# One transformer layer in fp32 on one NeuronCore: the last chunk's attention tiles move from the third to the second feed-forward phase, and the third chunk's gate and up go by Strassen's method too

## The chip, the core and the metric

The kernel runs on one core of a Trainium2 chip. The metric is the device time of one execution in microseconds (us), lower is better. The engines are PE (TensorE, the matmuls), PEld (its weight loads), DVE (VectorE), ACT (ScalarE), POOL (GpSimd) and SP (SyncE), which here issues nearly all DMAs in one queue, in program order.

## The reference, cut to what matters

One layer of a hybrid model works on 2048 prompt tokens and 64 sample tokens (8 sequences of 8), model width 1024, feed-forward width 2816, all in fp32:

```python
hn = rmsnorm(x, w_pre_mix)
z = hn @ w_in                       # gated linear attention, window attention, gates
mix = concat([o_gla, o_window]) @ w_out
h = x + rmsnorm(mix, w_post_mix)
f = rmsnorm(h, w_pre_ffn)
f = (silu(f @ w_gate) * (f @ w_up)) @ w_down
h = h + rmsnorm(f, w_post_ffn)
h = h + sigmoid(h @ w_ple_gate) * (p @ w_ple_proj)
```

Between `z` and `mix` stand a gated linear recurrence with a state and a window attention with sinks; the sample tokens use a cached state and cached keys and values.

## The kernel before

**Chunks and phases.** The prompt is cut into 4 chunks of 512 tokens; the last chunk (c = 3, "wide") has the 64 sample tokens too, 576 columns. Features lie on the partitions, tokens on the free axis. For each chunk there is a phase `z` (input projection), `out` (output projection M), `ffn` (F: gate, up, down) and `ple` (P: the last gate). Their order is the list `PHASES`: z0, z1, out0, z2, ffn0, out1, ple0, z3, ffn1, out2, ple1, ffn2, out3, ple2, ffn3, ple3. A phase is a list of units; a unit is one weight block of 128 x 1024 and, for 512 tokens, 24 matmuls.

**Split products.** Each fp32 operand is held as a high and a low part (`wh`, `wl` for weights; `bh`/`bl`, `dh`/`dl`, `gh`/`gl` for activations) of type fp32r, and a product is three matmuls: wh x high, wh x low, wl x high. The first chunk's phases read the raw weights, split them and store the halves to DRAM (`whd`, `wld`); later phases load the halves into one of three slots.

**One order for all engines.** Each unit is cut into parts (`PARTS`, 2, and 4 in z1). `beside(kind, c, part, step)` hangs a step of other work after a part: norms, splits, gates, the attention tiles, loads. Every engine walks the same list of units and parts and does its own share; SP does too, so a wait of SP holds the DMAs behind it. Weights of unit n are issued at unit n - 3 or one after the unit that held the slot before.

**Attention tiles.** The 128-token tiles of a chunk (4 a chunk, 16 steps each), the 4 sample tiles (10 steps) and the `head` steps that follow lie beside the dense phases: chunk 0 in z1 (one step a part), chunk 1 in ffn0, chunk 2 in ffn1 (1.9 parts a step), chunk 3 with the samples in ffn2 (1.1 parts a step). They write `mixO`, which the O split of the next `out` phase reads.

**Strassen's method in ffn3.** Gate and up of two feature blocks (a pair j of 11) and two token halves are a 2 x 2 block product; it takes 7 products instead of 8 (`PRODUCTS`, order 1, 2, 6, 7, 5, 4, 3). Each is a unit of kind "s": 24 matmuls of half the tokens (288 columns), line 2374. The seven token sums (`token_sum`, `tokens_step`, tiles `tok`) are built once from the normalised `mixO` in the last units of ple2 and the first of ffn3. Weight sums are made anew for each pair: `load_quarter` (the "qload" step) brings four raw quarters, `weight_sums` adds them on DVE, `make` splits them on ACT and DVE; products 1, 2 and 4 load stored halves. `part_copy` (ACT) and `part_add` (DVE) take each product out of PSUM into `res2`; `tanh_pair`, `silu_pair` and `late_pair` make the down operand of the pair. The down units ("dn") stay ordinary.

Of the kernel before, what the change touches and what calls it, by code (L numbers as in the profile page):

```python
# [126 lines left out]
def phase_units(kind, c):  # L127
# [62 lines left out]
PARTS = [4 if (u.kind, u.c) == ("z", 1) else 2 for u in UNITS]  # L190
# [14 lines left out]
for _n, _u in enumerate(UNITS):  # L205
# [87 lines left out]
SPLITS = ["X0", "X1", "O0", "X2", "F0", "O1", "P0", "X3", "F1", "O2", "P1", "F2", "O3", "P2", "P3"]  # L293
# [29 lines left out]
def embedding_norm(kind, c, name):  # L323
# [12 lines left out]
TOKEN_STEPS = [[1], [2], [3], [], [6], [7], [5], [4]]  # L336
RAW_ORDER = ["11", "22", "21", "12"]
# [30 lines left out]
def o_split(c):  # L368

    early = 0 if c == 0 else KM - 2 if wide(c) else KM  # L370
    for i in range(0, early, 2):
        beside("ffn", c - 1, 2 * len(FFN) - 4 + i // 2, "sp", f"O{c}", OUT_K[i:i + 2])
    if early < KM:
        beside("out", c, 0, "sp", f"O{c}", OUT_K[early:])


def schedule():
# [45 lines left out]
    assert t <= 2 * len(FFN), t  # L423
# [3 lines left out]
    for w in RAW_ORDER:  # L427
        beside("out", 3, 0, "qload", 0, w)
    norm_steps("out", 3, "P2", 1, 4, 8, sp=True)
    beside("out", 3, 6, "sums", 0, 0)  # L430
    beside("out", 3, 7, "sums", 0, 1)
    beside("out", 3, 7, "sums", 0, 2)
# [54 lines left out]
def build(nc, A, O):  # L487
    ctx = ExitStack()
    with ctx:
# [31 lines left out]
        tab = nc.alloc_sbuf_tensor_at("tab", [P, 2, WIDE], f32, offset=ta_at)  # L521
# [36 lines left out]
        def put(region, offset, name, shape, dt=f32, over=0):  # L558
# [20 lines left out]
        piece = 4 * HW * 4  # L579
        places = [("B", i * piece) for i in range(11)] + [("R", 2 * n_), ("R", 2 * n_ + piece)]  # L580
        pieces = [put(r_, o, f"tok{i}", [P, 4, HW], f32r, over=SZ["C"] if r_ == "B" else 0)
                  for i, (r_, o) in enumerate(places)]
        pieces.append(nc.alloc_sbuf_tensor_at("tok13", [P, 4, HW], f32r, offset=sq_at))
        tok = {p: (pieces[2 * i], pieces[2 * i + 1]) for i, p in enumerate((1, 2, 3, 6, 7, 5, 4))}
        res2 = [put("R", w_, "res2_0", [P, 2, 2, WIDE]),
                nc.alloc_sbuf_tensor_at("res2_1", [P, 2, 2, WIDE], f32, offset=mixF_at)]
        q_odd = {"11": ssq_at, "22": start["R"] + w_ + 4 * WIDE * 4, "21": mixF_at + 4 * WIDE * 4,
                 "12": start["O"] + 3 * KP * WIDE * 4}
        q_raw = [{w: nc.alloc_sbuf_tensor_at(f"q_raw{w}_{i}", [P, 2, KM * P // 2], f32, offset=o) for w, o in q.items()}
                 for i, q in enumerate((q_even, q_odd))]  # L590
        t2 = nc.alloc_sbuf_tensor_at("t2", [P, 4, HW], f32, offset=sq_at)
        gh_end = nc.alloc_sbuf_tensor_at("gh_end", [P, 2, WIDE], f32r, offset=mixF_at)
        gl_end = nc.alloc_sbuf_tensor_at("gl_end", [P, 2, WIDE], f32r, offset=mixF_at + 2 * WIDE * 4)
# [65 lines left out]

        zd = nc.dram_tensor("zd", [P, ZN, SEQ], f32).ap()  # L660
# [19 lines left out]
        def pair_bank(j, other):  # L680

            return (j + 1 + PLAIN[GROUP[("dn", 3, 0, 0)]] + other) % 2

        def pair_acc(j, other):

            b = pair_bank(j, other)
            return ps[:, 4 + 2 * b:6 + 2 * b, 0:HW]

        def quarter(m, n):

            return mixO[:, 4 * m:4 * m + 4, HW * n:HW * n + HW]

        def res_quarter(j, m, n):

            return res2[j % 2][:, :, m, HW * n:HW * n + HW]

        def fast_g(j):

            return (gh_end, gl_end, slice(0, 2)) if j == PAIRS - 1 else (gh3, gl3, slice(2 * j % 4, 2 * j % 4 + 2))
# [221 lines left out]
        def _(sp):  # L921

            def load_weights(n):
# [19 lines left out]
                if UNITS[n].kind == "s":  # L943
                    j, p = UNITS[n].w[1:]
# [27 lines left out]
            def load_quarter(j, where):  # L972
# [1890 lines left out]
```

## Time and profile before

| what | us |
|---|---|
| runs (three) | 2721.07, 2723.37, 2726.5; median 2723.37 |
| profiled execution, its own time | 2730.03 |
| its span, first to last instruction | 2728.2 |
| PE busy | 2655.7 |
| DVE busy | 1362.9 |
| ACT busy | 943.4 |
| mean granted clock of TensorE | 0.991 |

A phase is read by cutting the span where its first matmul starts and the next phase's does. PE's matmuls overlap in the profile, so that the distance from one start to the next is the time of one, not its duration. "Busy" of PE says little; waits of PE stand in brackets in the timeline.

### The profile page before, as it was taken

Reading aid. Unit: us, or ns where it says so; the run is one execution under the profiler, and the core shown is the slowest. Engines: PE = TensorE matmul, PEld = TensorE weight load, DVE = VectorE, ACT = ScalarE, POOL = GpSimd, SP = SyncE. Lnnn points to the kernel's source line nnn. Section 1 sums busy time; section 2 is a strip of 40 time slices with the busy share of each in tenths; the row PEclk is TensorE's granted clock in tenths of the full one; section 3 lists DMA queues with packets and bytes.
Section 4 is the critical chain, followed back from the end, with each engine's and each line's share of the span. In section 5 each row is a group of like instructions: output and inputs, shape, how many; then the busy total and the mean of one; then the engine's idle time right before and its main releaser. Section 6 shows DMA issues by size and latency. Waiting matters only on the chain.

```text
span 2728.2 us, 38657 instructions
## 1 busy us (share of the span) xinstructions
PE 2655.7 (97%) x15096; PEld 2217.9 (81%) x15096; DVE 1362.9 (50%) x2246; ACT 943.4 (35%) x1777; POOL 197.7 (7%) x384
## 2 busy tenths in 40 slices
PE   6999999999999989999999999999999998999998
PEld 4777777777787769987778777777777888999998
DVE  5455553655565664033433557444224667455544
ACT  4345532443334443123222343433112344323222
POOL 0032000111010000011110001111000000000000
PEclk9999999999999999999999999999999999999999
DMA  7865577877777696655544577444445675555454
GB/s 254 312 227 185 193 286 250 272 248 249 252 243 248 233 356 196 222 186 181 176 157 169 191 248 262 162 170 158 157 142 198 229 272 181 186 185 185 163 189 143
DMA packets 226118, 580.89 MB, mean 213 GB/s; under 512 B 25856, under 2 KB 64640, under 8 KB 225536
## 3 DMA queue, kind: packets, MB, share of 16 engines
q1 hardware_dynamic: 225296, 576.31, 61.0%
q8 instruction: 121, 1.98, 0.3%
q0 software_dynamic: 640, 2.10, 0.2%
q14 instruction: 61, 0.50, 0.1%
HBM read 431.85 MB, written 147.65 MB: 212 GB/s over the span
## 4 chain that ended last, share of the span: by engine, by line
PE 87%; DVE 5%; ACT 2%; DMA 2%; issue 2%; SPq 1%; POOL 0%; DVEq 0%; ACTq 0%; POOLq 0%
PE ps L2429 49%; PE ps L2292 20%; PE ps L2374 9%; PE ps L2514 2%; PE ps L2534 1%; PE ps L2596 1%; PE ps L2634 1%; DMA wh<-whd 1%; PE ps L2618 1%; PE ps L2623 1%; DMA wld<-wl 1%; PE ps L2462 1%; DVE wl L1782 0%; DVE ssq L1936 0%; ACT wh L1328 0%
## 5 line engine op out<-in xcount | busy, mean ns | idle before, releaser
L2429 PE MATMUL ps<-bh,wh 128*128 128x512 f32 (+1 forms) x1008 | 366.7, 381 | 3.3 <-ACT ta L1367 1.3
L2429 PE MATMUL ps<-bl,wh 128*128 128x512 f32 (+1 forms) x1008 | 361.6, 376 | 0.0
L2429 PE MATMUL ps<-bh,wl 128*128 128x512 f32 (+1 forms) x1008 | 361.2, 375 | 0.0
L2429 PE MATMUL ps<-gh,wh 128*128 128x512 f32 (+1 forms) x848 | 283.1, 365 | 7.2 <-issue 3.3
L2429 PE MATMUL ps<-gl,wh 128*128 128x512 f32 (+1 forms) x848 | 278.7, 359 | 0.0
L2429 PE MATMUL ps<-gh,wl 128*128 128x512 f32 (+1 forms) x848 | 278.4, 359 | 0.0
L2374 PE MATMUL ps<-tok,wh 128*128 128x288 f32 x1232 | 250.6, 299 | 8.8 <-issue 5.2
L2429 PEld LDWEIGHTS ps<-bh,wh 128*128 128x128 f32 x1008 | 184.5, 189 | 44.1 <-issue 8.4
L1809 DVE TENSOR_TENSOR mixF<-mixF,ps 128x512 f32<-128x512 f32 (+1 forms) x160 | 112.2, 703 | 213.6 <-PE ps L2429 213.4
L2429 PEld LDWEIGHTS ps<-bh,wl 128*128 128x128 f32 x1008 | 185.0, 189 | 35.9
L2429 PEld LDWEIGHTS ps<-bl,wh 128*128 128x128 f32 x1008 | 185.1, 189 | 33.5
L2374 PEld LDWEIGHTS ps<-tok,wh 128*128 128x128 f32 x1232 | 201.1, 191 | 10.2 <-issue 10.2
L1782 DVE TENSOR_TENSOR wl<-w_raw,wh 128x1024 fp32r<-128x1024 f32 x102 | 125.4, 1230 | 153.1 <-ACT wh L1328 153.0
L1799 DVE SCALAR_TENSOR_TENSOR tb<-ta,ps 128x512 f32<-128x512 f32 x66 | 45.3, 687 | 282.1 <-ACT ta L1350 282.1
L2374 PE MATMUL ps<-tok,wl 128*128 128x288 f32 x616 | 183.7, 298 | 0.0
L2429 PEld LDWEIGHTS ps<-gh,wh 128*128 128x128 f32 x848 | 151.9, 189 | 38.9 <-issue 6.5
L2292 PE MATMUL ps<-bh,wh 128*128 128x512 f32 (+1 forms) x640 | 166.6, 399 | 8.8 <-ACT bh L1514 4.7
L2429 PEld LDWEIGHTS ps<-gh,wl 128*128 128x128 f32 x848 | 152.2, 190 | 23.8
L2429 PEld LDWEIGHTS ps<-gl,wh 128*128 128x128 f32 x848 | 152.2, 190 | 21.4
L2292 PE MATMUL ps<-bl,wh 128*128 128x512 f32 (+1 forms) x640 | 166.8, 395 | 0.0
L1328 ACT ACTIVATE wh<-w_raw 128x1024 fp32r<-128x1024 f32 x102 | 107.5, 1055 | 162.4 <-PE ps L2429 64.0
L2292 PE MATMUL ps<-bh,wl 128*128 128x512 f32 (+1 forms) x640 | 160.7, 389 | 0.0
(246 smaller groups left out, 4466.7 us busy)
## 6 DMA issues: line engine op xcount, KB each, us to landing
wl<-wld SPq DMA_DIRECT2D x295, 512.0 KB, 4.6
wh<-whd SPq DMA_DIRECT2D x275, 512.0 KB, 3.6
w_raw<-in_w SPq DMA_DIRECT2D x102, 512.0 KB, 4.8
whd<-wh SPq DMA_DIRECT2D x102, 512.0 KB, 5.4
wld<-wl SPq DMA_DIRECT2D x102, 512.0 KB, 6.2
q_raw<-in_w SPq DMA_DIRECT2D x44, 512.0 KB, 6.8
zt<-zd SPq DMA_DIRECT2D x16, 1024.0 KB, 7.5
zd<-zst SPq DMA_DIRECT2D x56, 256.0 KB, 4.9
```

The costliest lines, as they stand in the source:

```text
L1328: A_(wh[s][:], w_raw[s][:], ACT.Copy).then_inc(w_hi, 1)
L1782: V.tensor_tensor(wl[s][:, hb], w_raw[s][:, hb], wh[s][:, hb].bitcast(f32), ALU.subtract).then_inc(w_lod, 1)
L1799: V.scalar_tensor_tensor(flat(tb[:, 0:w], c), flat(ta[:, 0:w], c), 1.0, acc(g, c), ALU.add, ALU.mult).then_inc(ev[PLAIN[g] % 2], 1)
L1809: V.tensor_tensor(flat(mF(c, m), c), flat(mF(c, m), c), acc(g, c), ALU.add).then_inc(ev[PLAIN[g] % 2], 1)
L2292: mm = MM(out, ww[SLOT[n]][:, blk * P:blk * P + P], xx[:, k, r_], start=(first and x == kinds[0]), stop=(last_ and x == kinds[-1]))
L2374: mm = MM(out, ww[s][:, at], tok[p][xx][:, k, :], start=(p in (1, 2, 7) and k == 0 and y == 0), stop=(k == 3 and y == 2), skip_group_check ...
L2429: last = MM(out, ww[SLOT[n]][:, w_], xx[:, kk, r_], start=(j == 0 and x == 0), stop=(j == len(ks) - 1 and x == 2))
L2462: last = MM(ps[LR_COLS * j:LR_COLS * (j + 1), b + hh, 0:r_.stop - r_.start], w_lr[:, k, :], part[:, k, r_].bitcast(f32), start=(n == 0 and ...
L2514: last = MM(level_bank(r_, l, w)[:, q * 2 * rt:(q + 1) * 2 * rt].rearrange("p (h i) -> p h i", h=2), kd[i % 4][rows(r_), q, 0:w], qd[i % 4 ...
L2534: last = MM(score_bank(m, g), zt[t % 2][rows(g), ZSQ + m, :], kw[t % 2][rows(g), :, :], start=True, stop=True)
L2596: last = TR(key_bank(hf, g)[:, m * P:(m + 1) * P], sc[:, hf, m, g, :], ident[:])
L2618: MM(out[:, sp_], s_, qe[:, q, sp_], start=(j == 0 and b == 0), stop=False)
```

## The change

Gate and up of chunk 2 go by the seven products too, with 256 columns each, so ffn2 has ffn3's order of units (`FAST`). All names of the method get the chunk as an argument, and the counts of the semaphores go on from chunk 2 to chunk 3. The places of the token sums, the raw quarters and the results of chunk 2 take the room in which chunk 3's tiles stood in ffn2; so these tiles run in ffn1, behind chunk 2's. ffn1 gets 4 parts to a unit, and a tile step comes every 1.3 parts. `mixO` of chunk 2 and then of chunk 3 is stored to DRAM (`md`, steps "mix_out") and loaded back (steps "mix_in") before its O split. The F2 split goes; the first raw quarters and weight sums of chunk 2 come in out2 (`before_fast`), its token sums in ple1 and ffn2 (`fast_steps`). Both chunks' last ple eviction beside the products moves from 3 to 5 parts behind. The step "keep" (copies of caches to outputs) moves from part 4 to part 60 of ffn3.

```diff
+def fast_ffn(c):
+
+    return c >= 2
...
-        for u in FAST if wide(c) else FFN:
+        for u in FAST if fast_ffn(c) else FFN:
...
-PARTS = [4 if (u.kind, u.c) == ("z", 1) else 2 for u in UNITS]
+PARTS = [4 if (u.kind, u.c) == ("z", 1) or BOUNDS[("ffn", 1)][0] <= n < BOUNDS[("ffn", 1)][1] else 2
+         for n, u in enumerate(UNITS)]
...
+def before_fast(c, norm):
+
+    for w in RAW_ORDER:
+        beside("out", c, 0, "qload", c, 0, w)
+    norm()
+    beside("out", c, 6, "sums", c, 0, 0)
+    beside("out", c, 7, "sums", c, 0, 1)
+    beside("out", c, 7, "sums", c, 0, 2)
+
+
+def fast_steps(c):
+
+    for p, i in ((15, 0), (17, 1), (18, 2), (19, 3), (20, 4)):
+        beside("ple", c - 1, p, "tokens", c, i)
+    beside("ffn", c, 2, "tokens", c, 5)
+    beside("ffn", c, 4, "tokens", c, 6)
+    beside("ffn", c, 5, "tokens", c, 7)
+    for j in range(1, PAIRS):
+        for i in range(4):
+            at = 4 if (c, j) == (3, 1) and i > 1 else i
+            BESIDE[PART0[S_UNIT[(c, j - 1, PRODUCTS[at])]]].append(("qload", c, j, RAW_ORDER[i]))
...
+    last = FIRST[("ffn", c)] - 1
+    EVICT_GATE[PART0[last + 1]].remove((last, 0))
+    EVICT_GATE[PART0[last + 1] + 5].insert(0, (last, 0))
...
-    t = tile_steps("ffn", 1, 2, 1.9, chunk_tiles(2))
-    t = head_steps("ffn", 1, t + 1, 2)
+    t = tile_steps("ffn", 1, 2, 1.3, chunk_tiles(2))
+    beside("ffn", 1, t + 2, "mix_out", 2, 1)
+    t = head_steps("ffn", 1, t + 1, 2, (1.5, 1))
+    beside("ffn", 1, t, "mix_out", 2, 0)
+    beside("ffn", 1, t, "tload", 3 * TILES)
+    t = tile_steps("ffn", 1, t + 12, 1.3, chunk_tiles(3))
+    beside("ffn", 1, t + 2, "mix_out", 3, 1)
+    beside("ffn", 1, t + 2, "mix_in", 2, 1)
+    t = head_steps("ffn", 1, t + 1, 3, (1.2, 0.6))
+    beside("ffn", 1, t, "mix_out", 3, 0)
+    beside("ffn", 1, t, "mix_in", 2, 0)
     beside("ffn", 1, t, "pload", 1)
...
-    beside("ple", 1, 6, "tload", 3 * TILES)
...
-    t = tile_steps("ffn", 2, 2, 1.1, chunk_tiles(3))
-    t = head_steps("ffn", 2, t + 1, 3)
+    fast_steps(2)
+    beside("ffn", 2, 12, "mix_in", 3, 1)
+    beside("ffn", 2, 12, "mix_in", 3, 0)
...
-    beside("ffn", 3, 4, "keep")
+    fast_steps(3)
+    beside("ffn", 3, 60, "keep")
...
+                elif what == "mix_out":
+
+                    c, i = a
+                    t = chunk_tiles(c)[-1]
+                    if i:
+                        sp.wait_ge(a_pv.sem, a_pv.at(t, 1 if t < NT else DB))
+                    else:
+                        sp.wait_ge(h_o, H_O[c])
+                    sp.dma_start(md[c][:, 4 * i:4 * i + 4, :], mixO[:, 4 * i:4 * i + 4, 0:width(c)]
+                                 ).then_inc(mix_out[i], 16)
+                elif what == "mix_in":
+
+                    c, i = a
+                    sp.wait_ge(mix_out[i], 16 * 2)
+                    if c == 3:
+                        sp.wait_ge(tok_lo, tokens_no(2, TOK_ORDER[-1]))
+                    sp.dma_start(mixO[:, 4 * i:4 * i + 4, 0:width(c)], md[c][:, 4 * i:4 * i + 4, :]
+                                 ).then_inc(mix_in[i], 16)
```

## Rows read from the trace of the kernel before

**Rows 1.** The page: its span, and the chain that ended last by line.

```profile
span 2728.2 us, 38657 instructions
...
PE ps L2429 49%; PE ps L2292 20%; PE ps L2374 9%; PE ps L2514 2%; PE ps L2534 1%; PE ps L2596 1%; PE ps L2634 1%; DMA wh<-whd 1%; PE ps L2618 1%; PE ps L2623 1%; DMA wld<-wl 1%; PE ps L2462 1%; DVE wl L1782 0%; DVE ssq L1936 0%; ACT wh L1328 0%
```

**Rows 2.** Windows: z 1, ffn 1, out 2, ffn 2, ffn 3 (span, busy of engines).

```profile
144.37:309.10 164.73, 160.86 (x1029) 124.18 (x1029) 88.52 (x223) 85.13 (x214) 40.87 (x78) 0.99 0.54 183
1145.28:1571.48 426.20, 425.03 (x2182) 338.65 (x2181) 174.95 (x341) 110.82 (x258) 43.99 (x80) 1.00 0.50 176
1571.48:1616.48 45.00, 45.00 (x194) 36.56 (x195) 27.73 (x42) 18.86 (x31) 0.00 (x0) 1.00 0.65 234
...
1674.93:2139.48 464.55, 462.59 (x2697) 366.59 (x2696) 196.66 (x467) 134.03 (x364) 55.48 (x132) 0.99 0.49 168
...
2251.41:2653.75 402.34, 393.48 (x2905) 391.36 (x2905) 213.17 (x207) 131.48 (x150) 0.00 (x0) 0.99 0.52 182
```

**Rows 3.** Timeline of PE in ple 1, 72 matmuls apart (start, us).

```profile
1628.58 0.40 PE L2429 MATMUL ps<-dh,wh 128*128 128x512 f32 x1
...
1645.28 0.39 PE L2429 MATMUL ps<-dh,wh 128*128 128x512 f32 x1
```

**Rows 4.** Timeline of PE in ffn 3, 336 matmuls apart.

```profile
2356.14 0.43 PE L2374 MATMUL ps<-tok,wh 128*128 128x288 f32 x2
...
2400.89 0.43 PE L2429 MATMUL ps<-gh,wh 128*128 128x288 f32 x2
```

**Rows 5.** Timeline of PE in ffn 2, five matmuls of 64 columns apart.

```profile
2085.80 0.28 PE L2493 MATMUL ps<-h_part,mean_r 128*128 128x64 f32 x1
...
2086.36 0.28 PE L2494 MATMUL ps<-h_part,mean_r 128*128 128x64 f32 x1
```

**Rows 6.** Windows: end of ffn 2, first pair of ffn 3 (third from last: clock).

```profile
2125.55:2139.48 13.93, 12.65 (x49) 8.40 (x48) 10.11 (x16) 6.90 (x12) 0.00 (x0) 1.00 0.43 152
2251.41:2284.93 33.52, 27.37 (x169) 26.77 (x170) 23.02 (x21) 11.95 (x13) 0.00 (x0) 0.85 0.53 178
```

**Rows 7.** Timeline of PE, first pair of ffn 3: waits in brackets.

```profile
2263.57 0.50 PE L2374 MATMUL ps<-tok,wh 128*128 128x288 f32 x2 [2.34 <-DVE res L1859]
...
2268.98 0.50 PE L2374 MATMUL ps<-tok,wh 128*128 128x288 f32 x2 [0.46 <-ACT res L1395]
...
2275.76 0.82 PE L2374 MATMUL ps<-tok,wh 128*128 128x288 f32 x2 [3.34 <-issue]
...
2281.65 0.52 PE L2374 MATMUL ps<-tok,wh 128*128 128x288 f32 x2
```

**Rows 8.** Timeline of DVE in the same stretch: a token operation.

```profile
2256.14 1.36 DVE L1881 TENSOR_TENSOR tok<-t,tok 128x1152 fp32r<-128x1152 f32 x1
```

**Rows 9.** Chain of waits in the same stretch: copies, then the load.

```profile
2265.39 0.69 SPq L1156
...
2266.19 8.13 DMA wh<-whd
```

**Rows 10.** Timeline of SP: loads in out 3, and one in ffn 3.

```profile
2139.39 0.32 SPq L957 DMA_DIRECT2D wh<-whd  x1
...
2148.90 0.80 SPq L958 DMA_DIRECT2D wl<-wld  x1
...
2366.33 0.47 SPq L952 DMA_DIRECT2D wl<-wld  x1
```

**Rows 11.** DMA issues around 2366.33: KB each, us to landing.

```profile
wl<-wld SPq DMA_DIRECT2D x1, 512.0 KB, 5.1
```

**Rows 12.** Windows of line 2514 alone: z 1 and ffn 1, PE busy second.

```profile
144.37:309.10 164.73, 17.35 (x224) 14.39 (x224) 0.99 0.54 183
1145.28:1571.48 426.20, 15.31 (x224) 13.78 (x224) 1.00 0.50 176
```

**Rows 13.** Timeline of PE behind a sample tile's last step, seven matmuls apart.

```profile
1940.74 0.63 PE L2429 MATMUL ps<-gh,wh 128*128 128x512 f32 x1
...
1943.72 0.49 PE L2429 MATMUL ps<-gl,wh 128*128 128x512 f32 x1
```

**Rows 14.** Timeline of PE in out 3, the fourth unit.

```profile
2160.63 0.50 PE L2429 MATMUL ps<-bh,wh 128*128 128x288 f32 x2 [1.27 <-issue]
```

More of the change, by code:

```diff
@@ L133, in phase_units @@
         out = []
-        for u in FAST if wide(c) else FFN:
+        for u in FAST if fast_ffn(c) else FFN:
             if u[0] == "s":
-                out.append(Unit("s", c, u, [(u[1:], [(k, k) for k in range(KM)])]))
+                out.append(Unit("s", c, u, [((c,) + u[1:], [(k, k) for k in range(KM)])]))
                 continue
@@ L426, in schedule @@
     o_split(3)
[L427 to L432, printed above, removed]
+    before_fast(3, lambda: norm_steps("out", 3, "P2", 1, 4, 8, sp=True))
     squares_of_mix(3)
@@ L578, in build @@
         mixF3 = put("R", 2 * n_ + 2 * 4 * HW * 4, "mixF3", [P, KM, WIDE])
[L579 to L591, printed above, removed]
@@ L592, in build @@
-        gh_end = nc.alloc_sbuf_tensor_at("gh_end", [P, 2, WIDE], f32r, offset=mixF_at)
-        gl_end = nc.alloc_sbuf_tensor_at("gl_end", [P, 2, WIDE], f32r, offset=mixF_at + 2 * WIDE * 4)
+        half3, half2 = 4 * HW * 4, 4 * PT // 2 * 4
+        places3 = [("B", i * half3) for i in range(11)] + [("R", 2 * n_), ("R", 2 * n_ + half3)]
+        pieces3 = [put(r_, o, f"tok3_{i}", [P, 4, HW], f32r, over=SZ["C"] if r_ == "B" else 0)
+                   for i, (r_, o) in enumerate(places3)]
+        pieces3.append(nc.alloc_sbuf_tensor_at("tok3_13", [P, 4, HW], f32r, offset=sq_at))
@@ new lines, in build @@
+        places2 = [("B", i * half2) for i in range(8)] + [("R", 2 * n_ + i * half2) for i in range(3)] + \
+            [("R", i * half2) for i in range(3)]
+        pieces2 = [put(r_, o, f"tok2_{i}", [P, 4, PT // 2], f32r) for i, (r_, o) in enumerate(places2)]
+        tok = {c: {p: (x[2 * i], x[2 * i + 1]) for i, p in enumerate((1, 2, 3, 6, 7, 5, 4))}
+               for c, x in ((2, pieces2), (3, pieces3))}
+        res2 = {2: [put("R", n_ + i * 8 * PT * 2, f"res2_2{i}", [P, 2, 2, PT]) for i in range(2)],
+                3: [put("R", w_, "res2_30", [P, 2, 2, WIDE]),
+                    nc.alloc_sbuf_tensor_at("res2_31", [P, 2, 2, WIDE], f32, offset=mixF_at)]}
@@ L678, in bank_before, with pair_bank, pair_acc, quarter @@
             return PLAIN_AT[PLAIN[g] - 2]
[L680 to L699, printed above, removed]
+        def pair_bank(c, j, other):
+            return (j + 1 + PLAIN[GROUP[("dn", c, 0, 0)]] + other) % 2
+        def pair_acc(c, j, other):
+            b = pair_bank(c, j, other)
+            return ps[:, 4 + 2 * b:6 + 2 * b, 0:width(c) // 2]
+        def quarter(c, m, n):
+            h_ = width(c) // 2
+            return mixO[:, 4 * m:4 * m + 4, h_ * n:h_ * n + h_]
+        def res_quarter(c, j, m, n):
+            h_ = width(c) // 2
+            return res2[c][j % 2][:, :, m, h_ * n:h_ * n + h_]
+        def fast_g(c, j):
+            if j == PAIRS - 1:
+                return gh_end[c], gl_end[c], slice(0, 2)
+            return (gh3, gl3)[0:2] + (slice(2 * j % 4, 2 * j % 4 + 2),) if wide(c) else \
+                (gh, gl, slice(2 * j % 4, 2 * j % 4 + 2))
+        def raw_in(c, j, where):
+            return q_in[j % 2][where], 16 * ((c - 2) * (PAIRS // 2 + 1 - j % 2) + j // 2 + 1)
         def banks(b, c, part=slice(0, P)):
@@ L898, in build @@
                       "F1": phase_done("out", 1), "O2": GROUP[("u", 1, KF - 1)] + 1, "P1": phase_done("z", 3),
-                      "F2": phase_done("out", 2), "O3": GROUP[("u", 2, KF - 1)] + 1, "P2": phase_done("ple", 1),
-                      "P3": s_done()}
-        TOK_ORDER = [1, 2, 3, 6, 7, 5, 4]
+                      "O3": s_done(2), "P2": phase_done("ffn", 2),
+                      "P3": s_done(3)}
         SUM_NO = {5: 1, 7: 2, 6: 3, 3: 4}
@@ L970, in load_x, with load_quarter @@
                 sp.dma_start(dst, x_chunk("x", c, k)).then_inc(x_in[k], 16)
-            def load_quarter(j, where):
-                if j == 0 and where == RAW_ORDER[0]:
+            def load_quarter(c, j, where):
+                if (c, j, where) == (2, 0, RAW_ORDER[0]):
                     t = NT + NS - 1
@@ L1421, in token_sum @@
                     if p == 1:
-                        act.wait_ge(gd, phase_done("out", 3))
+                        act.wait_ge(gd, phase_done("out", c))
                     at = {1: (0, 0), 2: (1, 0), 3: (1, 1)}[p]
                 else:
-                    act.wait_ge(v_tok, {6: 2, 7: 3, 5: 1, 4: 4}[p])
+                    act.wait_ge(v_tok, 4 * (c - 2) + {6: 2, 7: 3, 5: 1, 4: 4}[p])
                     at = {6: (1, 1), 7: (0, 1), 5: (0, 0), 4: (1, 0)}[p]
-                if p == 5:
-                    act.wait_ge(gd, GROUP[("proj", 2, KM - 1)] + 1)
-                A_(tok[p][0][:, :, :], t2[:, :, :] if p == 6 else quarter(*at), ACT.Copy).then_inc(tok_hi, 1)
+                if p == (5 if wide(c) else 7):
+                    act.wait_ge(gd, GROUP[("proj", c - 1, KM - 1)] + 1)
+                if p == 4 and not wide(c):
+                    act.wait_ge(gd, phase_done("ple", c - 1))
+                A_(tok[c][p][0][:, :, :], t2[c][:, :, :] if p == 6 else quarter(c, *at), ACT.Copy).then_inc(tok_hi, 1)
             def late(what, *a):
@@ new lines, in late_pair, with token_small @@
+            def late_pair(c, j):
+                dve.wait_ge(a_gh, split_no(c, 2 * j))
+                hi, lo, fs = fast_g(c, j)
+                V.scalar_tensor_tensor(lo[:, fs, :], tab[c][:, :, :], 0.5, hi[:, fs, :].bitcast(f32), ALU.mult,
+                                       ALU.subtract).then_inc(v_gl, 1)
+            def token_small(c, p, src):
+                dve.wait_ge(tok_hi, tokens_no(c, p))
+                hi, lo = tok[c][p]
+                if p == 5 and not wide(c):
+                    dve.wait_ge(gd, phase_done("ple", c - 1))
@@ L1913, in late @@
+                    dve.wait_ge(tok_lo, tokens_no(c, 6))
+                    token_small(c, 4, quarter(c, 1, 0))
             def late(what, *a):
@@ L2373, in fast @@
                     for y, (ww, xx) in enumerate(((wh, 0), (wh, 1), (wl, 0))):
-                        mm = MM(out, ww[s][:, at], tok[p][xx][:, k, :], start=(p in (1, 2, 7) and k == 0 and y == 0),
+                        mm = MM(out, ww[s][:, at], tok[c][p][xx][:, k, :], start=(p in (1, 2, 7) and k == 0 and y == 0),
                                 stop=(k == 3 and y == 2), skip_group_check=True)
```

316 lines of the change are left out of this document (168 added, 148 removed).

## The prediction

> **What bounds the kernel now.** I read the page first: the profiled execution spans 2728.2 us, and the chain of waits runs through the dense matmuls, 49% through line 2429, 20% through line 2292 and 9% through the Strassen line 2374 [rows 1]. So the matmul count and the time of one matmul set the end, and a stall counts only where PE stands. Then I cut the span at the first matmul of each phase [rows 2]: ffn 1 takes 426.20 us, ffn 2 464.55, ffn 3 402.34, and z 1, the one phase where tiles already run at four parts to a unit, 164.73. The matmul timeline shows why columns are time. Three units (72 matmuls) of 512 columns go from 1628.58 to 1645.28, 231.9 ns each [rows 3]; fourteen Strassen units (336 matmuls) of 288 columns from 2356.14 to 2400.89, 133.2 ns each [rows 4]; eight of 64 columns follow each other at 112 ns, the floor that a fresh weight load for every matmul leaves [rows 5].
>
> ffn 1 and ffn 2 each hold 1584 dense matmuls, 367.3 us at 231.9 ns. What is above that is tiles, heads and ends: 58.9 us in ffn 1 (four prompt tiles), 97.2 in ffn 2 (four prompt, four sample tiles). ffn 3 has 2904 matmuls, 386.8 us at 133.2; its other 15.5 us are stalls. Two short windows say where [rows 6]: the first pair of products takes 33.52 us for 168 matmuls (22.4 at 133.2), 11.1 over. The last two down units of ffn 2 take 13.93 for 48 (11.1), 2.8 over.
>
> **The change part by part.** All is counted against 2728.2 us of span (2730.03 with what lies around it); that execution is 6.7 us above the median shown, 2723.37, and I take the difference over to the median.
>
> Gate and up of chunk 2: 44 units of 24 matmuls of 512 columns go (1056 x 231.9 = 244.9 us); 77 product units of 24 of 256 columns come (1848). No row has 256 columns. The line through 288 at 133.2 and 512 at 231.9 gives 119.1; half the 512 row gives 116, the lower bound; no gain below 288 columns gives 133.2, the upper. I take 119, being near a measured point: 219.9 us, so 25.0 us less. The 22 down units stay at 512 columns.
>
> The Trainium skill (TensorE: Matmul & The Clock Gate, Back-to-back issue gap) puts the gap at N/2.4 plus 2.5 ns: 215.8 for 512 columns where the rows show 231.9 [rows 3], 109.2 for 256. By the Trainium skill's formula the products would take 18 us less than I sum; I hold to the rows. The Trainium skill (same page, Why this matters for your kernels) advises dimensions of 512 and more, which speaks against halving the tokens.
>
> The first pair of products in ffn 2. In ffn 3 PE waits three times there [rows 7]: 2.34 us for a DVE add, then for an ACT copy until 2268.98, then 3.34 us for a load; after the first and the last gap the clock falls, so the unit from 2275.76 takes 5.89 us instead of 3.20 (the window's granted clock is 0.85 [rows 6], a part at 1.2 GHz). The first two waits are DVE's: token operations of 1152 elements at 1.36 us in a row [rows 8]. The sixth product of the pair waits because SP, held by the last y store, then issues the four cache copies and only then the load, which lands 8.13 us later [rows 9]. In ffn 2 there are no such copies, and the y store stands two parts later, behind a DVE add that PE wants. The DVE queue still sets the start of the fifth product: 2268.98 is 17.6 us after the phase began, where four units are 12.8 at 288 columns and 11.4 at 256. With 1024 elements instead of 1152 the queue is some 2 us shorter, so PE is 4.2 late; one fall of the clock adds about 2.0. I take 6.2, between 0 (if the reordering frees DVE) and the 11.1 of today.
>
> Weight traffic per product is unchanged but there is less time for it. A product that loads from DRAM is loaded two units ahead: wl for the unit that starts at 2356.14 + 5 x 3.20 = 2372.1 was issued at 2366.33 [rows 10] and took 5.1 us [rows 11], 0.7 early. At 24 x 119 = 2.86 us a unit the lead shrinks by 0.7 to nothing. I take 2 us for ffn 2; the bounds are 0 and 14 (fifteen such units, 0.9 each). DVE and ACT evict one unit behind PE and have 2.86 us for an operation of 0.7; I cost them at nothing, and this cover goes if a unit nears their 1.36 us operations put end to end.
>
> ffn 2 thus takes 219.9 + 122.4 (down) + 6.2 + 2 + 2.8 (end, as now) = 353.3 us, 111.3 less.
>
> The tiles moved to ffn 1 bring 97.2 - 2.8 = 94.4 us with them. What is new is their density: 1.3 quarter-units to a step, with ffn 1 at about 527 us over 264 parts 2.0 us a part and 2.6 a step. z 1 has 2.3 a step (164.73 / 72 parts). The level products of its four prompt tiles take 17.35 us there and 15.31 in ffn 1 today [rows 12]: 0.5 a tile for density, 4.1 for eight. Denser still is seen for prompt tiles only. After the last step of a sample tile PE's clock falls: seven matmul periods from 1940.74 to 1943.72, 426 ns each [rows 13], some 1.8 us per sample tile, already in the 97.2. With shorter dense stretches between the steps it may fall longer; I take 2 us more (bounds -2 and 7, the fall once more per tile). SP gets four stores and waits for a landed store before the reloads; behind them stand weight loads that have two units (11 us) in ffn 1, against some 10 for 1 MB by twice the 5.1 of [rows 11], so nothing. The reloads, two in ffn 1 and two in ffn 2 behind the tokens, are wanted only by the O splits. ffn 1: 100.5 us more.
>
> out 2 now gets the first four raw quarters on SP between the residual and a weight load. out 3 has this today: from 2139.39 to the wl of 2148.90 SP issues 6.5 MB (one weight load of two halves, p, eight residual pieces, four quarters, one load) [rows 10], and the unit that needs the last starts at 2160.63 after a wait [rows 14], 21.2 us later. Without p it is 6.0 MB, 19.5 us; out 2 wants it after three units of 5.57, 16.7. So 2.8 us late (bounds 0 and 5 with a fall of the clock). The four quarter sums (1024 elements, 1.2 us each by the 1.36 of 1152 [rows 8]) go on DVE, which is busy 27.73 of 45.00 us there [rows 2]; behind them stand norm steps that only ple 1 wants, so nothing. The F split that leaves ple 1 makes room for the token operations; nothing.
>
> ffn 3: the cache copies move to part 60, so the load after the fifth product no longer waits: of the 11.1 remain 4.8 and one fall of 2.0; 4.3 less. At part 60 the copies stand ahead of one load of 512 KB with a lead of 6.2 us; landing in 8.13 as in [rows 9] it is late by 1.5 to 2. 2.6 less (bounds 0 and 8).
>
> Sum: +100.5 + 2.8 - 111.3 - 2.6 = -10.6 us, from 2723.4 to **2712.8**.
>
> **The rivals.** (a) Slower: 256 columns are no faster than 288, because the load of fresh weights binds. For it: 64 columns take 112 ns, not a quarter of 288; against it: that floor is below 119. At 133.2 ns the products cost 26.2 us more, 2739. It decides from 124.7 ns on (10.6 us over 1848). Chance 0.10.
> (b) The product streams at its columns' bare time and only the load floor holds, 112 ns as in [rows 5]: 12.9 us less, 2700. The Trainium skill's gap formula (the page and section above) would say about this; the 512 rows do not follow it. Chance 0.07.
> (c) Loads come late in ffn 2, since more bytes per us lengthen their landing: 14 us instead of 2, 2725, no change. For it: the 0.7 us margin; against it: DMA is at 0.52 in ffn 3 [rows 2]. Chance 0.11.
> (d) The sample tiles of ffn 1 are too dense: eight steps now have 21 us where ffn 2 gives 31 (8 x 1.1 parts of 464.55 / 132); if each tile's chain, with its state store and reload, runs 2.5 us late and the clock falls once more, 4 x (2.5 + 1.8) less the 2 in the sum is 15 us, 2728, slower by a little or no change. For it: no row has sample tiles this dense; against it: PE never waits for them today. Chance 0.12.
>
> **How the numbers follow.** The forecast has 0.60, and its own range is 2704 to 2720. Within 0.2% (5.4 us, about what a measurement tells from no change) lie most of (c), half of (d) and a tip of the forecast. Faster: 0.57 of the forecast and (b), 0.64. Same: 0.03 + 0.09 + 0.06 = 0.18. Slower: (a) and the rest of (c) and (d), 0.18. The range takes in (b) and (c) and (d), 2699 to 2729.
>
> **What would show it.** Products of ffn 2 about 119 ns apart and the phase near 353 us; ffn 1 near 527 with no wait of PE on DVE or ACT in tile steps; the first pair of ffn 3 without the wait for a load; one wait in out 2 before its fourth unit. A period above 125 ns, repeated waits on wl before the product numbered 4, or a granted clock in ffn 1 below 0.97 would make the forecast wrong.

## The result and the profile after

The changed kernel takes 2758.09 us (median of 4 runs, 2755.63 to 2761.45), the kernel before beside it 2723.48 us: ratio 1.0127, 95% interval 1.0115 to 1.014. It is slower by 1.3%; the prediction was 2712.8 us, its range 2699 to 2729. The profiled execution spans 2759.6 us, 31.4 more than before.

Windows of the changed kernel: ffn 1, out 2, ffn 2, ffn 3 (span, busy of PE, PEld, DVE, ACT, POOL, then granted clock, DMA share, GB/s), then two short ones ahead of and behind one wait of PE in ffn 1.

```profile
1143.88:1714.25 570.37, 540.46 (x3295) 420.47 (x3293) 290.54 (x693) 207.75 (x558) 97.59 (x212) 0.95 0.47 159
1714.25:1762.55 48.30, 45.25 (x195) 36.48 (x196) 32.44 (x46) 18.85 (x31) 0.00 (x0) 1.00 0.72 261
1820.90:2174.18 353.28, 345.65 (x2377) 319.15 (x2377) 199.48 (x206) 127.06 (x153) 0.00 (x0) 1.00 0.60 202
2285.86:2685.26 399.40, 390.39 (x2905) 388.45 (x2905) 213.22 (x207) 131.43 (x150) 0.00 (x0) 1.00 0.54 183
...
1160.00:1169.00 9.00, 9.00 (x52) 7.19 (x51) 8.05 (x20) 3.14 (x11) 1.45 (x3) 1.00 0.49 155
1173.81:1178.61 4.80, 4.80 (x23) 4.00 (x24) 2.50 (x9) 3.30 (x8) 0.00 (x0) 0.50 0.00 0
```

Against [rows 2], three of the four phases stand where the prediction put them: out 2 at 48.3 us (47.8), ffn 2 at 353.3 (353.3), ffn 3 at 399.4 (399.7). Only ffn 1 does not: 570.4 where 526.7 was forecast, 43.7 us too long. Its granted clock is 0.95, below the 0.97 that the prediction named as a sign against itself.

Waits of PE in ffn 1 of the changed kernel (line, releaser, us in total, times, longest):

```profile
PE ps L2619 <- DVE qd L2182: 11.3, 8, 3.7
PE ps L2534 <- DVE tb L1898: 6.4, 2, 4.7
PE ps L2534 <- DVE tb L1903: 4.3, 1, 4.3
PE ps L2534 <- DVE mixF L1908: 2.5, 3, 1.2
PE ps L2598 <- DVE h_part L2130: 2.4, 1, 2.4
PE ps L2534 <- ACT mixF L1445: 1.9, 1, 1.9
```

With two small ones these are 29.4 us; in the kernel before the same list holds 0.7 us for ffn 1 and 1.6 for ffn 2. How such a wait comes about is seen in the timeline. The fence follows one prompt tile (to 1173.81), then the last chunk's head (1646 to 1657), then single rows of out 2, ffn 2 and ffn 3.

```profile
1164.32 2.28 DVE L2216 TENSOR_REDUCE st<-sc 128x8 f32<-128x2048 f32 x1
...
1167.10 0.51 ACT L1724 ACTIVATE sc<-sc,st 128x256 f32<-128x256 f32 x1 [2.81 <-DVE st L2224]
...
1171.13 0.49 ACT L1724 ACTIVATE sc<-sc,st 128x256 f32<-128x256 f32 x1
...
1171.72 0.57 ACT L1441 ACTIVATE ta<-ps 128x512 f32<-128x512 f32 x1
1172.33 0.69 DVE L1898 SCALAR_TENSOR_TENSOR tb<-ta,ps 128x512 f32<-128x512 f32 x1 [3.00 <-ACT ta L1441]
1172.94 0.42 DVE L2177 TENSOR_TENSOR kd<-zt,e_lev 128x256 f32<-128x256 f32 x1
1173.27 0.48 DVE L2182 TENSOR_TENSOR qd<-qm,e_lev 128x128 f32<-128x128 f32 x2
...
1173.81 1.44 PE L2619 MATMUL ps<-qd,kd 64*128 64x128 f32 x10 [3.67 <-DVE qd L2182]
...
1646.89 1.28 ACT L1408 ACT_TABLE_LOAD   x1
1648.19 2.12 ACT L1664 ACTIVATE hu<-ps,cols 128x1024 f32<-128x1024 f32 x2
1650.19 2.00 ACT L1669 ACTIVATE hrs<-hu 128x1024 f32<-128x1024 f32 x2
...
1652.22 1.28 ACT L1408 ACT_TABLE_LOAD   x1
1653.51 0.60 ACT L1441 ACTIVATE ta<-ps 128x512 f32<-128x512 f32 x1
1653.56 2.47 DVE L2142 SCALAR_TENSOR_TENSOR hu<-ps,cols,hu 128x1024 f32<-128x1024 f32 x2
...
1655.95 0.68 DVE L1898 SCALAR_TENSOR_TENSOR tb<-ta,ps 128x512 f32<-128x512 f32 x1
...
1656.88 0.77 PE L2534 MATMUL ps<-gh,wh 128*128 128x512 f32 x1 [4.69 <-DVE tb L1898]
...
1734.69 0.47 PE L2534 MATMUL ps<-bh,wh 128*128 128x512 f32 x1 [3.05 <-issue]
...
1833.02 1.22 DVE L2010 TENSOR_TENSOR mixO<-mixO,t 128x1024 f32<-128x1024 f32 x1
...
1834.27 1.06 ACT L1523 ACTIVATE tok<-mixO 128x1024 fp32r<-128x1024 f32 x1 [4.80 <-DVE mixO L2010]
...
1835.95 0.77 PE L2479 MATMUL ps<-tok,wh 128*128 128x256 f32 x2 [3.24 <-ACT res L1487]
...
1973.26 0.40 PE L2479 MATMUL ps<-tok,wh 128*128 128x256 f32 x2
...
2013.10 0.39 PE L2534 MATMUL ps<-gh,wh 128*128 128x512 f32 x1
...
2413.87 0.51 PE L2479 MATMUL ps<-tok,wh 128*128 128x288 f32 x2 [3.37 <-issue]
```

Read the first story backwards. PE stands 3.67 us for the decays `qd`. DVE made them in 0.9 us, but they stood in its queue behind the gate's eviction `tb`, which waited 3.00 us for ACT's `ta`. ACT was not idle: from 1167.10 on it ran the tile's eight exponentials, and `ta` stood behind them. The exponentials began late because DVE's maximum over 2048 elements took 2.28 us. So a feed-forward eviction that has a whole unit to spare passes a delay of the tile's softmax on to the same tile's decays, which have none. The Trainium skill (Perfetto Trace Analysis, Tensor Engine Instruction) says that ACT's and DVE's queues are strictly first in, first out; by the rows above the trace agrees: kd follows tb 0.61 us after its start. Behind the wait the clock falls: the granted clock is 1.00 before it and 0.50, the lower level of 1.2 GHz, in the 4.8 us from its end on.

In the head the same happens with one block on ACT: a table load, four activations and the next table load, from 1646.89 to 1653.51, 6.6 us, longer than the 5.57 us of a unit that the gate's eviction may be late. `ta` comes at its end, `tb` behind another DVE operation of the head, and PE stands 4.69 us.

### The profile page after: what moved, and what is told of

It is laid out like the page before. It is cut to its first block, busy times and chain, and to the rows that moved or that the text cites. A ratio compares the mean times of both kernels' runs of the same rounds, so it can differ in the third digit from the quotient of the medians.

```text
span 2759.6 us, 40621 instructions
## 1 busy us (share of the span) xinstructions
PE 2651.1 (96%) x15888; PEld 2248.6 (81%) x15888; DVE 1485.0 (54%) x2337; ACT 1032.1 (37%) x1862; POOL 195.6 (7%) x384
## 4 chain that ended last, share of the span: by engine, by line
PE 47%; DVE 5%; issue 2%; ACT 2%; DMA 1%; SPq 0%; DVEq 0%; ACTq 0%
PE ps L2534 26%; PE ps L2479 16%; PE ps L2619 1%; DMA og<-ogd 1%; PE ps L2701 1%; PE ps L2723 1%; PE ps L2639 1%; PE ps L2739 0%; DVE A_t L2198 0%; DVE mixO L2069 0%; DMA wh<-whd 0%; PE ps L2728 0%; ACT sc L1724 0%; PE ps L2397 0%; DVE mixF L1908 0%
## 5 line engine op out<-in xcount | busy, mean ns | idle before, releaser
L2479 PE MATMUL ps<-tok,wh 128*128 128x256 f32 (+1 forms) x2464 | 469.1, 290 | 16.7 <-issue 7.6
L2479 PEld LDWEIGHTS ps<-tok,wh 128*128 128x128 f32 x2464 | 389.4, 190 | 19.9 <-issue 19.3
L2479 PE MATMUL ps<-tok,wl 128*128 128x256 f32 (+1 forms) x1232 | 355.9, 289 | 0.0
L2534 PE MATMUL ps<-bh,wh 128*128 128x512 f32 (+1 forms) x664 | 232.6, 376 | 6.5 <-issue 4.2
L2479 PEld LDWEIGHTS ps<-tok,wl 128*128 128x128 f32 x1232 | 233.3, 189 | 0.0
L2534 PE MATMUL ps<-bh,wl 128*128 128x512 f32 (+1 forms) x664 | 227.1, 368 | 0.0
L2534 PE MATMUL ps<-bl,wh 128*128 128x512 f32 (+1 forms) x664 | 226.8, 367 | 0.0
L1925 DVE TENSOR_TENSOR wl<-q_raw,wh 128x1024 fp32r<-128x1024 f32 x88 | 107.6, 1222 | 135.9 <-ACT wh L1475 135.8
L2397 PE MATMUL ps<-bh,wh 128*128 128x512 f32 (+1 forms) x632 | 164.2, 398 | 8.8 <-ACT bh L1610 4.7
L2397 PE MATMUL ps<-bl,wh 128*128 128x512 f32 (+1 forms) x632 | 164.9, 395 | 0.0
L2397 PE MATMUL ps<-bh,wl 128*128 128x512 f32 (+1 forms) x632 | 158.9, 389 | 0.0
L2397 PEld LDWEIGHTS ps<-bh,wh 128*128 128x128 f32 x632 | 116.4, 190 | 39.8 <-ACT bh L1610 4.3
L2534 PEld LDWEIGHTS ps<-bh,wh 128*128 128x128 f32 x664 | 120.9, 191 | 33.5 <-issue 12.7
```

Source lines behind the costliest of these rows:

```text
L1925: V.tensor_tensor(wl[s][:], q_raw[c][j % 2][SUM_AT[p]][:, :, :].rearrange("p u k -> p (u k)"), wh[s][:].bitcast(f32), ALU.subtract).then_i ...
L2397: mm = MM(out, ww[SLOT[n]][:, blk * P:blk * P + P], xx[:, k, r_], start=(first and x == kinds[0]), stop=(last_ and x == kinds[-1]))
L2479: mm = MM(out, ww[s][:, at], tok[c][p][xx][:, k, :], start=(p in (1, 2, 7) and k == 0 and y == 0), stop=(k == 3 and y == 2), skip_group_ch ...
L2534: last = MM(out, ww[SLOT[n]][:, w_], xx[:, kk, r_], start=(j == 0 and x == 0), stop=(j == len(ks) - 1 and x == 2))
```

## The experiments

Two theories stood against each other at first. **Q**: the steps stand so close that tile work and evictions block each other in the in-order queues of DVE and ACT. **S**: the dense sample tiles cost, by their small matmuls at the lower clock (rival (d) of the prediction). Ratios are to runs of the kernel before on the same chip; its median there lies between 2722.89 and 2724.53 us, so that times of different chips are comparable to within about 2 us.

**One part of the change alone: chunk 2's tiles at the new density**, in the kernel before.

```diff
+PARTS = [4 if (u.kind, u.c) == ("z", 1) or <in ffn 1> else 2 ...]
-    t = tile_steps("ffn", 1, 2, 1.9, chunk_tiles(2))
-    t = head_steps("ffn", 1, t + 1, 2)
+    t = tile_steps("ffn", 1, 2, 1.3, chunk_tiles(2))
+    t = head_steps("ffn", 1, t + 1, 2, 1.5)
```

> The kernel before with one part of the change alone: in the second feed-forward phase every unit has four parts, the third chunk's tile steps stand 1.3 quarter units apart (before: 1.9 half units) and its heads 1.5 apart. The last chunk's tiles and Strassen's method stay as they were before. Theory Q (tile steps and feed-forward evictions stand in DVE's and ACT's in-order queues; when they come close together, PE waits): in the changed kernel PE waited some 13 us in this chunk's tiles and heads and lost some 8 us to the clock behind these waits, so the phase grows from 426 us by 15 to 22 us and the kernel takes about 2740 us, with waits of PE's level steps on DVE's qd. Rival S (only the closely packed sample tiles cost, by their small matmuls at the lower clock): no sample tiles are moved here, so the phase grows by at most 3 us, to about 2726 us.

Measured: 2740.8 us, ratio 1.0061 (1.0046 to 1.0076); ffn 1 takes 444.4 us, 18.2 more than in [rows 2]. PE's waits in it:

```profile
PE ps L2516 <- DVE qd L2079: 4.7, 3, 3.7
PE ps L2431 <- DVE tb L1806: 4.3, 1, 4.3
PE ps L2431 <- ACT mixF L1356: 1.8, 1, 1.8
```

No sample tile, no Strassen product and no store of `mixO` stands in this phase, and 17 us are there; the first long wait is the 3.67 us of the changed kernel again. S falls as the main cause. It keeps a part: the sample tiles do lose more to the clock than before (see below).

**The same at 2.0 quarter units a step** (heads 2.0 too), between 1.3 and the 3.8 of before:

> The kernel before with the second feed-forward phase's units in four parts, the third chunk's tile steps 2.0 quarter units apart and its heads 2.0 (at 1.3 and 1.5 apart the kernel took 2740.8 us; before, 3.8 and 2.0). Theory Q: half again as much time between steps lets the eight exponentials end before the next decays are due, so most of the 17 us go: the phase within 4 us of 426 us, the kernel 2722 to 2728 us. Rival (the price rises evenly with the number of steps in a given time, so that part of it stays): 2731 us or more.

Measured: 2723.42 us, ratio 1.0004 (0.9995 to 1.0014), ffn 1 at 426.7 us, no wait in a tile step. The price does not rise evenly with the density: against 3.8 it is nothing at 2.0 and 17 us at 1.3. Tiles and heads were moved together, so the two runs don't tell their shares.

**Short evictions on DVE**, in the changed kernel:

```diff
-    V.scalar_tensor_tensor(flat(tb[:, 0:w], c), flat(ta[:, 0:w], c), 1.0, acc(g, c), ...)
+    V.scalar_tensor_tensor(tb[:, 0:64], ta[:, 0:64], 1.0, acc(g, c)[:, 0:64], ...)   # and up, down
```

> The changed kernel with DVE's evictions of the second feed-forward phase (gate, up, and the adding of down) cut to 64 of 512 columns; the rest of the second chunk's feed-forward result is left out, all waits and the number of instructions stay. Theory Q: DVE's queue gets shorter by about 0.6 to 1 us for each of some 60 evictions, PE's waits of about 30 us and most of the clock falls behind them go, so the phase falls from 570 us to 530 to 540 us and the kernel takes 2718 to 2728 us. Rival S (sample tiles and clock): the waits go but the phase keeps what it lost there, no more than 10 us fall away, 2748 us or more. Rival A (ACT's exponentials alone hold up the queue): the waits on tb stay as long as now and less than 10 us fall away.

Measured: 2747.06 us, 11 us below the changed kernel; ratio to before 1.0086 (1.0071 to 1.0101). This is far from theory Q's 30 to 40 us and just past the 10 us that both rivals allowed: DVE loses 40 us of work in ffn 1 (290.5 to 250.4 busy) and PE gets back 18.7 (570.4 to 551.7). The waits stay in kind:

```profile
PE ps L2626 <- DVE qd L2189: 7.7, 5, 3.2
PE ps L2541 <- DVE tb L1900: 4.1, 2, 3.4
```

Theory Q in its first form, the sum of work on DVE, was too simple. Even an eviction of 0.22 us holds the queue while it waits for ACT:

```profile
1169.83 0.22 DVE L1900 SCALAR_TENSOR_TENSOR tb<-ta,ps 128x64 f32<-128x64 f32 x1 [3.00 <-ACT ta L1441]
1169.97 0.42 DVE L2184 TENSOR_TENSOR kd<-zt,e_lev 128x256 f32<-128x256 f32 x1
1170.30 0.48 DVE L2189 TENSOR_TENSOR qd<-qm,e_lev 128x128 f32<-128x128 f32 x2
```

What counts is the order in the queues; the next four runs try that, each free of left-out work.

**DVE's tile steps ahead of its evictions** in ffn 1's gate and up units. Turned round in every part of the phase, the order gave no time: the engines end up waiting for one another for ever. So the down units, and the parts in which a `gl` is due, keep the old order.

```diff
+    if steps_first:            # ffn 1, gate and up units, no gl due in this part
+        for s in BESIDE[p]: step(*s)
     for e in EVICT_GATE[p]: evict(*e)
...
-    for s in BESIDE[p]: step(*s)
+    for s in [] if steps_first else BESIDE[p]: step(*s)
```

> The changed kernel with one order turned round on DVE: in the gate and up units of the second feed-forward phase, where no gl is due in the same part, the tile and head steps of a part are issued ahead of that part's evictions. Nothing is left out. Theory Q, made finer by the run with short evictions (the eviction itself is short; it is its wait for ACT's ta, 3.0 us behind eight exponentials, that holds up the decays queued behind it): the waits of PE's level steps on qd shrink from 15 us in all to under 6 us and the clock falls behind them go, 8 to 15 us, to 2743 to 2750 us. If DVE's sum of work sets the time, the waits move to tb and the time stays within 4 us of 2758 us.

Measured: 2738.92 us, 19 below the changed kernel, more than expected; ratio 1.0054 (1.0039 to 1.0069). The waits on `qd` fall from 11.3 to 3.9 us. In the last head one on `tb` grew from 4.7 to 7.0, since there the evictions now stand behind the head:

```profile
PE ps L2539 <- DVE tb L1898: 8.3, 2, 7.0
PE ps L2624 <- DVE qd L2182: 3.9, 7, 1.3
```

**Exponentials in pairs** over the steps 6 to 9 (ACT), so that `ta` stands behind two:

```diff
-    s == 6: ... exps(t, (0, 1))   s == 7: ... exps(t, (2, 3))   s == 9, 10: normalise
+    s == 6: ... exps(t, (0,))     s == 7: ... exps(t, (1,))     s == 8: exps(t, (2,))
+    s == 9: exps(t, (3,))         s == 11: normalise            DVE denominators: step 10
```

> The changed kernel with ACT's exponentials of a prompt tile spread over the steps 6 to 9 (two in each) in place of four in each of the steps 6 and 7; the denominators on DVE go from step 8 to 10 and the scaling on ACT from 9 and 10 to 11, for the tiles of all chunks. Nothing is left out. Theory Q: ACT's eviction of the gate stands behind at most two exponentials, 1.4 us, so DVE's wait for ta and PE's waits on qd and on mixF fall by half or more: 8 to 15 us, to 2743 to 2750 us. If the order on DVE alone counts, or its sum of work: within 4 us of 2758 us.

Measured: 2744.67 us, 13 below; ratio 1.0085 (1.0065 to 1.0105). As expected: the waits on `qd` fall from 11.3 to 4.8 us. Those on `tb`, most of them in the heads, stay (10.7 us before, 11.6 now).

**Heads further apart:**

```diff
-    head_steps("ffn", 1, t + 1, 2, (1.5, 1)) ... t + 12 ... (1.2, 0.6)
+    head_steps("ffn", 1, t + 1, 2, (2, 1))   ... t + 8  ... (1.6, 1)
```

> The changed kernel with the heads' steps further apart in the second feed-forward phase: 2 quarter units for 1.5 in the third chunk, 1.6 and 1.0 for 1.2 and 0.6 in the last, the last chunk's first tile 8 parts behind the head instead of 12. Nothing is left out. Theory Q: the waits in the heads (1.7, 4.3, 1.2 us in the third chunk's; 4.7, 2.4, 1.0 us in the last's), 15 us with some 8 us of slow clock behind them, fall by half: 2746 to 2752 us. If the heads' price is one block of work on ACT (two table loads and four activations, about 7 us, longer than the 5.6 us unit that the gate's eviction has to spare) and not their density, it stays: 2754 us or more.

Measured: 2734.79 us, 23 below, twice the expected; ratio 1.0042 (1.0027 to 1.0057). All waits on `tb` and on `h_part` are gone, not half of them; what is left is

```profile
PE ps L2619 <- DVE qd L2182: 7.2, 6, 3.7
PE ps L2534 <- DVE mixF L1908: 3.9, 4, 2.3
```

The block on ACT is as long as it was (7.05 us from 1623.15 to 1630.20, with a pause of 0.44); at this distance it no longer meets the gate's eviction so late that PE stands. The edit also shifts the last chunk's tiles by one part against the units, and one of their waits on `qd` falls from 3.70 to 1.94 us, though their steps are as close as before. So part of the 23 us comes from where a step falls, not from distance; the run doesn't part the two.

**All three:**

> The three edits together: steps ahead of evictions on DVE, exponentials in pairs, heads further apart. Theory Q: PE's waits in the second feed-forward phase fall from 30 us to under 10 us and the clock falls of the prompt tiles and heads go; the phase takes 535 to 545 us and the kernel 2723 to 2733 us, level with the kernel before within 0.4%. If DVE's sum of work is the bound: 2750 us or more.

Measured: 2723.07 us, 35 below the changed kernel, ratio to before 0.9995 (0.9985 to 1.0005). Its ffn 1 and the longest waits of PE there:

```profile
1147.83:1676.77 528.94, 522.98 (x3295) 409.41 (x3293) 284.29 (x693) 207.65 (x558) 98.50 (x212) 0.98 0.51 172
```

```profile
PE ps L2542 <- DVE mixF L1911: 2.1, 3, 1.2
PE ps L2627 <- DVE qd L2185: 1.4, 3, 0.6
PE ps L2709 <- ACT sc L1734: 1.3, 1, 1.3
```

ffn 1 takes 528.9 us, 2.2 over the forecast of 526.7, with the same work and tile steps 1.3 quarter units apart as before. One by one the edits took 21.8, 18.5 and 28.1 us off this phase, together 41.4: they overlap, and no share can be given to each. The kernel gains less than the phase, in part because ffn 1 begins 4.0 us later here (1147.83 for 1143.88): 2.3 us stand already where z 1 begins, and 1.8 lie in z 1, whose exponentials are cut too.

**Exponentials cut two, two, four**, in place of four pairs, beside the other two edits:

> The changed kernel with the three edits (DVE's steps ahead of evictions, heads further apart at 2.0, 1.6 and 1.0, exponentials two, two and four in the steps 6 to 8 with denominators in step 9 and scaling in 10 and 11), the sample tiles as in the changed kernel. Nothing is left out. It tells which of the last two edits gave the gain over the run with three edits (2723.1 us): if the cut of the exponentials did, this is 2717 to 2720 us; if the sample tiles' step in two did, it is 2722 us or more.

Measured: 2718.19 us, ratio 0.9984 (0.9974 to 0.9994), ffn 1 at 525.7 us. That is in the range which its expectation gave to the cut of the exponentials, but the intervals of the two runs overlap (0.9974 to 0.9994 here, 0.9985 to 1.0005 with four pairs), so the gain over four pairs is not shown. The tile of the first story now reads:

```profile
1162.85 0.51 ACT L1724 ACTIVATE sc<-sc,st 128x256 f32<-128x256 f32 x1 [2.81 <-DVE st L2226]
...
1165.34 0.89 DVE L2184 TENSOR_TENSOR qd<-qm,e_lev 128x128 f32<-128x128 f32 x2
1165.41 0.58 ACT L1441 ACTIVATE ta<-ps 128x512 f32<-128x512 f32 x1
1165.74 2.00 PE L2627 MATMUL ps<-qd,kd 64*128 64x128 f32 x24
...
1166.90 0.67 DVE L1900 SCALAR_TENSOR_TENSOR tb<-ta,ps 128x512 f32<-128x512 f32 x1
```

ACT still waits 2.81 us for the maximum, but `ta` runs after four exponentials, `qd` ahead of `tb`, and PE's 24 level matmuls run through.

**The sample tiles' step 8 in two**, with the three edits in either cut (there with the last chunk's second head back at 0.6), and alone in the kernel before:

```diff
-    elif s == 8: out_gla(t); <window part>       # 48 small matmuls
+    elif s == 8: out_gla(t)
+    elif s == 9: <window part>                   # sample tiles 9 steps apart, not 8
```

> The three edits together and a fourth: PE's step 8 of a sample tile (48 small matmuls back to back, 4.4 us, after which 9 or 10 matmuls ran at 1.2 GHz) in two, 32 of them in step 8 and 16 in step 9, the sample tiles 9 steps apart instead of 8, the last chunk's second head at 0.6. Nothing is left out. Theory C (the clock falls after a long run of small matmuls, so that two short runs with dense work between them keep it up): the slow-clock excess of this phase, 10.1 us in the run with three edits, falls to under 4 us, the phase from 529 to 521 us or less, the kernel from 2723 to about 2715 us, faster than the kernel before by 0.3%. Rival (small matmuls at this density lower the clock however they are cut): the falls stay and the time is 2723 us or more.

> As the run with four edits, the exponentials cut otherwise: two in step 6, two in step 7, four in step 8, the denominators in step 9, the scaling in 10 and 11 as two halves. Nothing is left out. In the run with three edits PE waited 1.26 us for ACT's scaled scores in one tile. Theory Q: this wait goes and none comes in its place, 1 to 2 us less than the run with four edits in step 11. If the four exponentials in step 8 hold up the gate's eviction again, the waits on qd return and it is slower by 2 us or more.

> The kernel before with only the sample tiles' step 8 in two (step 8 and step 9, 9 steps apart instead of 8), in its third feed-forward phase. Theory C: the slow matmuls behind the sample tiles, 8 us of slow-clock excess in this phase, go, 6 to 8 us, 2716 to 2718 us. Rival: no change, 2723 us. It tells whether this edit needs the change at all.

Measured: 2719.57 us (0.9983, 0.9969 to 0.9997), 2717.13 us (0.9974, 0.996 to 0.9987) and 2722.41 us (0.999, 0.998 to 0.9999). Theory C had put the phase at 521 us or less in the first, which has 529.6 (the second 522.3), and a gain of 6 to 8 us on the third. Over the sample tiles the granted clock was 0.93 in the first (0.91 with three edits and one step) and 1.00 in the second, though both send PE the same steps there:

```profile
1506.00:1604.00 98.00, 98.00 (x758) 74.67 (x758) 28.08 (x122) 24.05 (x97) 9.98 (x46) 0.93 0.41 139
1506.00:1600.00 94.00, 94.00 (x775) 73.71 (x774) 29.64 (x124) 24.31 (x98) 8.59 (x43) 1.00 0.45 153
```

The clock also changes from run to run of one kernel: the first kernel's ten runs go from 2713.61 us at a mean granted clock of 0.994 to 2726.75 us at 0.988. Against the run with the exponentials cut alike, 2718.2 us, the second gains 1 us, which can't be told from nothing; the kernel before gains 1 to 2, with an interval that only just leaves out no change. Whether the cut keeps the clock up stays open. The second is the best version measured: 0.26% below the kernel before (0.13 to 0.40), 41 us below the changed one.

**`keep` alone at part 60**, in the kernel before:

> The kernel before with only the keep step moved from part 4 to part 60 of the last feed-forward phase. By the prediction's term the phase loses 2.6 us of waits on loads in its first pair: 2720.8 us. Rival: these waits have another cause, so that the time stays at 2723.4 us. The first pair of products shows whether PE still waits.

Measured: 2721.83 us, ratio 0.9997 (0.9987 to 1.0006): no change shown. The load wait of 3.3 us in the first pair is gone, and one of 2.7 us stands behind the copies at part 60 instead; ffn 3 takes 398.9 us, while the runs with `keep` at part 4 had 398.4, 399.1 and 399.8. The 402.3 of [rows 2] was a long one of these.

## Why the prediction was wrong

**ffn 1: the step that failed.** "z 1 has 2.3 a step ... 0.5 a tile for density, 4.1 for eight" took the price of density from z 1. There ACT empties PSUM alone: no tanh, no DVE operation that waits for it. In ffn 1 each gate goes PE, ACT, DVE, and DVE's part of it stands ahead of the tile's decays. The row of line 2514 [rows 12] measured PE's own matmuls, not what is queued behind what on DVE and ACT; and that a cover of one unit on the evictions might be used up by tile work was weighed for ffn 2, not here. The heads, moved to 1.5, 1.2 and 0.6 quarter units, got no price at all. Density was to bring 6.1 us (4.1 and 2 of clock) above the moved 94.4; it brought 49.8 (144.2 less 94.4). Of these 27.1 are waits (29.4 less 2.3). The other 22.7 fit the clock, by an estimate: 0.95 in 570.4 us is 10% of the time at 1.2 GHz, some 28 us lost, where ffn 2 had 0.99 and lost 5. The three edits of order and distance take 41.4 us of the 43.7 away, which shows the cause; they change no amount of work.

**Rival (d)** named density, but in the sample tiles. The long waits are in prompt tiles and heads, and the run with chunk 2's tiles alone has them without a sample tile. What came of it is the clock. In these windows around the sample tiles, of ffn 2 in the kernel before and of ffn 1 in the changed one, PE never stands:

```profile
1900.00:2060.00 160.00, 160.00 (x1060) 126.83 (x1059) 44.92 (x150) 33.95 (x115) 9.96 (x46) 0.96 0.46 159
1520.00:1645.00 125.00, 125.00 (x915) 97.03 (x914) 36.73 (x142) 36.14 (x123) 10.00 (x46) 0.90 0.44 145
```

By the estimate above 0.96 loses 6 us and 0.90 loses 12, so some 6 of the 22.7 us lie here, where the sum had 2; the three edits leave most of them (0.91 over 94 us with all three).

**256 columns: right.** Fourteen units, 336 matmuls, run from 1973.26 to 2013.10, 118.6 ns each, against 119; rivals (a) and (b) fall. The Trainium skill's formula (TensorE: Matmul & The Clock Gate, Back-to-back issue gap), which the page gives for a single matmul alone, would be 109.2; the trace does not follow it.

**First pair in ffn 2: right in its mechanism, near in size.** It was to be DVE's queue and 6.2 us. The fifth product starts at 1835.95, 15.0 us after the phase began (15.6 by the forecast), behind a wait of 3.24 us. The profile names ACT's `res`, but that copy stood on ACT behind a token step that had waited 4.80 us for DVE, which worked from 1821.76 to 1834.24 without a pause. Slow matmuls follow, and the pair ends at 1845.86, 5.0 us over its 168 matmuls at 118.6 ns. **Loads in ffn 2:** three waits on issue, 3.7 us in all, for the 2 assumed; rival (c) falls. That the phase comes out right to 0.1 us is luck: the pair is 1.2 us under its term, the loads over theirs. **out 2:** one wait ahead of its fourth unit, 3.05 us, for 2.8. **ffn 3:** 2.9 less as forecast (2.6), but by chance: the move of `keep` shifts the wait (3.37 us at 2413.87) and wins nothing that can be shown.

The sum without ffn 1 (+3.3, -111.3, -2.9; forecast +2.8, -111.3, -2.6) is within 0.2 us. With ffn 1 put in order the two best runs are 5.2 and 7.4 us under the kernel before measured beside them (2718.19 to 2723.36, 2717.13 to 2724.53), where the sum has 10.6. Of the difference 2.6 are the step `keep`, which wins nothing; the rest is of the size of the intervals and stays open.

## What to carry to other kernels

A density measured in one phase holds only for phases whose evictions take the same engines: before packing steps closer, follow one eviction through each in-order queue and ask what stands behind it while it waits. A short operation that waits is as bad a neighbour as a long one that runs, so put work that another engine needs at once ahead of evictions that have a unit to spare, and cut long runs of one engine's work where an eviction falls due. Test a packed schedule at two distances; the price here was none at 2.0 quarter units and 17 us at 1.3.

## What was not expected of the hardware

A wait of PE costs more than itself: behind the 3.67 us that end at 1173.81 the granted clock was 0.50 for the next 4.8 us. Taking 40 us of work off DVE gave PE 18.7 us, and turning the order on DVE round, with no work taken off, gave 21.8 us (570.4 to 548.6). In two runs with the same PE steps around the sample tiles the clock was 0.93 in one and 1.00 in the other.
